# Rotary tables over the attention output's buffer, the conformer channel norm ahead of the pass, the third pass's final scaling in two portions

## What was changed

The rotary tables of passes two to four move from the first two blocks of `xcur` to the place of `yAt`, the attention output, within `gT`; those of pass one stay. The conformer convolution's wanted end moves from 6 to 34 us ahead of the pass, and its channel norm from 10 and 14 us behind the pass's start to 26 and 20 us ahead of it, for passes two to four. The final scaling of pass three is made in two portions: blocks 4 to 7 about the end of the pass, blocks 0 to 3 some 34 us later, in pass four.

```diff
-    cosT = fixed([HT], F32, xcur.off)
-    sinT = fixed([HT], F32, xcur.off + 4096)
...
+    ROPE = [[fixed([HT], F32, o + i * 4096) for i in range(2)] for o in (xcur.off, R1 + 8192)]
...
+        cosT, sinT = ROPE[1 if H else 0]
...
-        def final_unit(c0, n):
+        def final_unit(c0, n, js=range(8)):
             cs = slice(c0, c0 + n)
-            rs = stat_rstd(n2[("y", c0)].all(), 1.0 / D, f32t((n,)))
-            for j in range(8):
+            if js[0] in (0, 4) and ("rs", c0) not in n2:
+                n2[("rs", c0)] = stat_rstd(n2[("y", c0)].all(), 1.0 / D, f32t((n,)))
+            rs = n2[("rs", c0)]
+            for j in js:
...
-                unit(d0 + (38 + max(c0 + PART, NB) * 0.0371 + 1 + c0 * 0.001 if last else 73 + c0 / NB), lambda c0=c0: final_unit(c0, PART))
+                if last:
+                    unit(d0 + 38 + max(c0 + PART, NB) * 0.0371 + 1 + c0 * 0.001, lambda c0=c0: final_unit(c0, PART))
+                else:
+                    unit(d0 + 76 + c0 / NB, lambda c0=c0: final_unit(c0, PART, (4, 5, 6, 7)))
+                    unit(d0 + 110 + 8 * c0 / NB, lambda c0=c0: final_unit(c0, PART, (0, 1, 2, 3)))
...
-            v0, v1 = c0 + 30, T["qkv"] - 6
+            v0, v1 = c0 + 30, T["qkv"] - 34
...
-                unit(T["qkv"] + 10 + 4 * b, lambda b=b: cln_unit(b))
+                unit(T["qkv"] - 26 + 6 * b, lambda b=b: cln_unit(b))
```

## The computation

```python
for l in range(2):
    xn = rmsnorm(x, norm_mix[l])
    z_a, z_b, q, k, v, z_d, z_g = split(xn @ w_in[l])
    y_a = u * (tril(w_s) @ layernorm(v_a) + b_s)               # u, v_a = split(gelu(z_a)), chunks of 128
    y_b = silu(layernorm(conv31(a * sigmoid(gate)) + b_dw))    # a, gate = split(z_b): conformer
    y_c = window_attention(rotary(q, cos, sin), rotary(k, cos, sin), v, sinks)   # window 128
    y_d = b * conv3(c * h)                                     # b, c, h = split(z_d): short convolution
    merged = sum(sigmoid(z_g[n]) * (y[n] @ w_branch[l, n]) for n in range(4))
    x = x + merged @ w_out[l]
    gate, up = split(rmsnorm(x, norm_ffn[l]) @ w_gate_up[l])
    x = x + (silu(gate) * up) @ w_down[l]
return rmsnorm(x, norm_final)
```

## Baseline

| what | us |
|---|---|
| median of 3 runs | 2442.73 |
| lowest and highest run | 2442.15, 2808.71 |
| the profiled execution | 2442.41 |
| its span, slowest core | 2441.4 |
| spans of the eight cores | 2431.3 to 2441.4 |
| TensorE matmul busy | 2377.3 (97%) |
| VectorE busy | 1475.7 (60%) |
| ScalarE busy | 861.9 (35%) |
| GpSimd busy | 456.7 (19%) |
| DMA, mean rate | 91 GB/s |

### Profiler output for the unedited kernel

One profiled execution on the slowest core, in us unless ns is written; L12 is line 12 of the kernel. 1 busy time (PEld: TensorE's weight loads), 2 busy tenths in 40 slices (PEclk: granted clock), 3 DMA queues, 4 the chain that ended last, 5 costly groups with the idle time before them and its releaser, 6 DMA issues.

```text
span 2441.4 us, 35545 instructions; the slowest of 8 cores (2431.3 to 2441.4 us)
## 1 busy us (share of the span) xinstructions
PE 2377.3 (97%) x12170; PEld 1113.5 (46%) x12170; DVE 1475.7 (60%) x2433; ACT 861.9 (35%) x1760; POOL 456.7 (19%) x519
## 2 busy tenths in 40 slices
PE   6999999999999999999999999999999899999998
PEld 2444444444444444444444444444444344444445
DVE  5287433899758543499939644379975764332213
ACT  3166443311135444412115554331114554331112
POOL 0041333000014234100002233400000333320000
PEclk9999999999999999999999999999999899999999
DMA  7122448433552337643364234844336324453433
GB/s 166 36 50 53 78 96 194 81 71 69 119 121 47 66 59 154 147 86 69 77 145 80 53 69 105 190 75 81 60 70 131 82 53 79 92 136 66 77 60 93
DMA packets 51217, 221.97 MB, mean 91 GB/s; under 512 B 4960, under 2 KB 9312, under 8 KB 40416
## 3 DMA queue, kind: packets, MB, share of 16 engines
q0 software_dynamic: 26640, 163.59, 37.6%
q1 hardware_dynamic: 24400, 56.10, 6.8%
HBM read 366.47 MB, written 16.78 MB: 157 GB/s over the span
## 4 chain that ended last, share of the span: by engine, by line
PE 92%; DVE 3%; DMA 3%; issue 1%; ACT 0%; POOL 0%; SPq 0%; DVEq 0%; ACTq 0%; POOLq 0%
PE psum L789 91%; DVE arena L859 1%; PE psum L793 1%; DMA y<-arena 1%; DVE arena L842 1%; DMA arena<-x 1%; DVE arena L865 1%; DMA arena<-rope 1%; DVE arena L852 0%; DMA arena<-win 0%; ACT arena L825 0%; POOL arena L842 0%; SPq L877 0%; ACT arena L831 0%; DVE arena L1029 0%
## 5 line engine op out<-in xcount | busy, mean ns | idle before, releaser
L789 PE MATMUL psum<-arena 128*128 128x512 bf16 (+3 forms) x11674 | 2359.9, 364 | 56.9 <-ACT arena L825 19.8
L789 PEld LDWEIGHTS psum<-arena 128*128 128x128 bf16 (+1 forms) x11674 | 1084.7, 99 | 1317.0 <-issue 123.5
L825 ACT ACTIVATE arena<-psum 128x512 f32<-128x512 f32 (+1 forms) x536 | 318.6, 598 | 933.9 <-PE psum L789 933.1
L859 DVE SCALAR_TENSOR_TENSOR arena<-arena 128x1024 f32<-128x1024 bf16 (+4 forms) x664 | 625.5, 983 | 29.6 <-ACT arena L825 21.5
L859 DVE SCALAR_TENSOR_TENSOR arena<-arena,psum 128x512 f32<-128x512 f32 (+1 forms) x288 | 196.3, 686 | 377.6 <-PE psum L789 342.6
L842 POOL TENSOR_TENSOR arena<-arena 128x512 bf16<-128x512 f32 (+1 forms) x264 | 331.5, 1262 | 480.6 <-DVE arena L859 401.9
L825 ACT ACTIVATE arena<-arena 128x512 bf16<-128x512 f32 (+6 forms) x386 | 208.0, 577 | 326.1 <-DVE arena L842 160.7
L842 DVE TENSOR_TENSOR arena<-psum,arena 128x512 bf16<-128x512 f32 (+1 forms) x288 | 193.4, 686 | 154.1 <-PE psum L789 138.8
L842 DVE TENSOR_TENSOR arena<-arena,psum 128x512 f32<-128x512 f32 (+2 forms) x100 | 66.2, 662 | 173.7 <-PE psum L789 172.3
L825 ACT ACTIVATE arena<-psum,arena 128x192 bf16<-128x192 f32 (+5 forms) x286 | 122.2, 439 | 82.1 <-PE psum L789 59.2
L831 ACT COPY arena<-psum 128x1024 bf16<-128x1024 bf16 (+2 forms) x108 | 83.3, 774 | 158.3 <-PE psum L789 108.7
(11 more groups left out here) (21 smaller groups left out, 224.6 us busy)
## 6 DMA issues: line engine op xcount, KB each, us to landing
arena<-wgu POOLq DMA_DIRECT2D x44, 1024.0 KB, 7.5
arena<-win POOLq DMA_DIRECT2D x48, 768.0 KB, 6.4
arena<-win POOLq DMA_DIRECT2D x27, 1024.0 KB, 9.9
arena<-wdn POOLq DMA_DIRECT2D x32, 704.0 KB, 6.0
arena<-x SPq DMA_DIRECT2D x24, 512.0 KB, 8.5
arena<-wbr POOLq DMA_DIRECT2D x16, 768.0 KB, 8.9
arena<-wout POOLq DMA_DIRECT2D x8, 1024.0 KB, 13.4
xmid<-arena SPq DMA_DIRECT2D x16, 512.0 KB, 8.5
```

The source lines that it names most:

```text
L789: return ((lambda: nc.tensor.matmul(o.ap, lhsT=l.ap, rhs=r.ap, start=start, stop=stop)), [l, r], [o])
L825: return nc.scalar.activation(out=o.ap, in_=i.ap, func=func, **kw)
L859: vec("dve", o, nel(a), lambda: nc.vector.scalar_tensor_tensor(out=o.ap, in0=a.ap, scalar=(sc.ap if isinstance(sc, Ref) else sc), in1=b.ap ...
```

## A guess before measuring

The prediction took TensorE, busy 2377.3 of 2441.4 us, to bound the kernel nearly everywhere. With 10 us back in pass four and some 7 in passes two and three, 2442.7 - 17 gave about 2425 us, range 2414 to 2438 us.

## On the chip

Change in run time: -0.65%.

| | before | changed |
|---|---|---|
| median of all 6 runs, us | 2443.64 | 2428.74 |
| median without the runs at a lowered clock, us | 2442.73 | 2427.22 |
| ratio, 95% interval | | 0.9935, 0.9921 to 0.9948 |
| the profiled execution, us | 2442.41 | 2429.16 |
| its span, slowest core, us | 2441.4 | 2428.1 |

The kernel became 0.65% faster, 15 to 16 us. In some executions of each of the six kernels shown here a die ran at a lowered mean clock, for a time 2 to 18% longer, and these are left out of every ratio and, from here on, of every median.

What follows compares the result with a forecast made beforehand.

Steps and rivals of the forecast that it cites:

- The sign: Whole kernel: faster, from 2442.7 to about 2425 us; chance of a time within 2% 0.96.
- the place: Starts of passes two, three and four: TensorE's idle time and lower-clock stretches, 12.4 us in pass four, 9.9 in the others.
- the main mechanism: Pass starts: table load leaves the final scaling's shadow; roughly 12.5 us of channel norm per pass moves into the down projection.
- the split of the sum between the passes: Pass starts: 10 us back of 12.4 in pass four, some 7 of 9.9 in passes two and three.
- Pass four: 10 us expected back: Start of pass four: 9.4 us of TensorE idle and about 3.0 us of clock lost, 10 of 12.4 us expected back.
- both causes: Start of pass four: late tables, VectorE waiting 7.05 us; at each start, roughly 12.5 us of channel norm on VectorE.
- Passes two and three: 7 us expected back: Their starts: 2.6 us idle plus 1.6 of clock, and 2.8 plus 2.9; some 7 of 9.9 us expected back.
- The slower case: Starts of passes two to four: tables late, norm crowds conv taps on VectorE; about 2460 us; slower by over 2%: 0.02.

## Afterwards

### Why the prediction was right, and which of its terms were mis-sized

The forecast was 2425 us, a gain of 17 us; the kernel took 2427.22 us, a gain of 15.5 us by the medians and 0.65% by the ratio. The sign, the place and the main mechanism held; the split of the sum between the passes did not. That the total came out so close is partly luck: pass four gave 2.2 us more than its term, passes two and three 3.8 us less than theirs.

**The main cause: the rotary tables of pass four no longer wait for the final scaling's stores.** With nothing but the tables moved, the start of pass four took 252.5 us in place of 260.0, and the kernel 2434.41 us against 2445.10 us of the kernel before beside it (ratio 0.9956). With the norm alone moved, VectorE waited 20.75 us for the tables, TensorE stood still for 17.88 us, and the kernel gained nothing (2447.13 us). In the kernel before, the two table loads were issued at 1890.81 us, after the sixteen stores, which had been issued from 1864.27 us on, and landed 15.9 to 16.7 us later; in the changed kernel they are issued at 1860.17 us, ahead of the stores, and land in 4.6 to 5.4 us. So the shared buffer cost twice: it held the issue back, and the loads then met other transfers in the DMA engines. These were the stores, and the weight loads even more: from 1892 to 1902 us the weight loads' queue took 83.6% of the engines and the queue of stores and tables 13.9%. The Trainium skill ("DMA: Bandwidth & Descriptors", section "Queues, rings and completion order") states that each DMA engine consumes the descriptors of a queue in ring order. By that, a load issued behind sixteen stores pays for what is left of them; the two landing times agree with it, but don't single the stores out, since on another core the second table landed 16 us after the last store had.

**Pass four: 10 us expected back, 12.2 measured.** The prediction took 9.4 us of idle time and 3.0 us of clock from one stretch of 20 us. Nearly all came back: on the slowest core, waits of TensorE fell from 12.5 to 4.1 us over 120 us of trace, and the lost clock, 4.2 us with the stretch next to it, went to zero. It took two of the three parts: the tables alone gave 7.5 us, for then VectorE, busy 19.75 of 20 us, became the limit; the channel norm ahead of the pass gave another 5.5 us, and the portions took 0.8 us back. The prediction named both causes and didn't say what each would bring. They don't pay each by itself: the norm ahead of the pass, with the tables where they were, made this start 6.1 us longer, because the norm's work had been filling the wait for the tables, and the stores, and with them the tables' load, then began some 9 us later in the pass.

**Passes two and three: 7 us expected back, 3.2 measured (1.9 and 1.3).** This is the term that was mis-sized. The step behind it was that VectorE, nearly full at these starts, held TensorE up because of the norm, so that with the norm gone most of the idle time (2.6 and 2.8 us) and of the lost clock (1.6 and 2.9 us) would return. The norm left, and the waits stayed. TensorE's waits from 680 to 800 us, on the slowest core, before:

```profile
PE psum L789 <- DVE arena L842: 2.7, 3, 1.8
PE psum L789 <- DVE arena L859: 1.4, 2, 1.0
PE psum L789 <- ACT arena L831: 0.4, 1, 0.4
```

and after:

```profile
PE psum L788 <- DVE arena L841: 2.6, 3, 1.5
PE psum L788 <- DVE arena L1105: 1.2, 1, 1.2
PE psum L792 <- DVE arena L851: 0.5, 1, 0.5
```

4.5 us against 4.3. On the cores whose traces hold every matmul, TensorE's idle time in the whole start went from 4.7 to 4.9 us to 4.4 us in pass two, and rose from 5.0 to 5.2 us to 6.0 or 6.1 us in pass three. VectorE's timeline of the changed kernel, in pass two, shows what holds TensorE there:

```profile
735.32 1.29 DVE L841 TENSOR_TENSOR arena<-psum,arena 128x512 f32<-128x512 f32 x2
736.52 1.65 DVE L864 COPY arena<-arena 64x512 bf16<-64x512 bf16 x2
738.18 1.29 DVE L841 TENSOR_TENSOR arena<-psum,arena 128x512 f32<-128x512 f32 x2
739.39 1.64 DVE L864 COPY arena<-arena 64x512 bf16<-64x512 bf16 x2
```

Each unit of queries costs VectorE two multiplications by the tables and two copies, 738.18 - 735.32 = 2.86 us. TensorE needs nine matmuls for it, about 1.9 us at the 0.213 us of one in the same stretch:

```profile
748.20 10.85 PE L788 MATMUL psum<-arena 128*128 128x512 bf16 x51 [0.22 <-DVE arena L841]
```

So this stretch is bound by VectorE with or without the norm.

What did come back is mostly clock, and less of it than the 1.6 and 2.9 us of the sum, which were read from the slowest core's stretches at 0.91 and 0.83. Before, five of the eight cores showed a lowered clock in each of the two stretches and three were free of it. In pass two the cores at 0.91 took 239.7 to 240.0 us for the start against 238.8 us at 1.00, so it cost 0.9 to 1.2 us; in pass three those at 0.83 took 259.9 to 260.0 us against 257.5 to 257.6 us, so it cost 2.3 to 2.5 us. In the changed kernel no core shows a lowered clock at the start of pass two, and all eight took 237.9 us, 0.9 us less than the free ones before. At the start of pass three six cores are free of it and took 258.0 to 258.1 us, 0.5 us more than the free ones before; the other two, the slowest core among them, show it later (0.84 from 1360 us on) and took 259.4 and 260.9 us. So in pass three the earlier norm paid through the clock alone, and not on every core. The tables alone, which leave the norm where it was, confirm it: four cores at 1.00 took 257.6 us, the other four 258.9 to 259.9 us.

**The slower case did not come.** It was that the table loads, bound in their new place to the end of the down projection, land too late in all three passes. In passes two and three they are indeed issued some 45 to 56 us later than before (pass two: 695.78 us against 639.95 and 649.44), but no engine waits for them, and they land in at most 8.0 us. The convolution taps on VectorE did not suffer from the earlier end either: the rest of passes two and three took 320.1 and 340.1 us in both kernels.

**The final scaling in two portions** was not given a term of its own in the sum, and needs none: with tables and norm moved, the scaling in one piece gave 247.0 us at the start of pass four and the portions 247.8 us.

### What to carry to other kernels

When a load is late, look at what lies under its destination and what that buffer's last reader waits for; a store as last reader cost twice here, in an issue 30 us later and a landing in 16 us in place of 5. Two waits that end at nearly the same place are not to be added: take the later one away first, and price the other by what is left, since work that fills someone else's wait is free until that wait is gone. Before moving work off a full engine, divide what stays by the unit: if it still takes longer per unit than the engine it feeds, as here 2.86 us against 1.9 us, the wait stays.

### What the runs showed of the hardware

- On the slowest core the time to landing of the same loads ran from 4.6 us, issued ahead of the stores, to 16.7 us behind them, and to 23.7 us on another core. The DMA engines' share was 0.78 while the early ones landed (1860 to 1866 us, changed kernel) and 0.93 while the late ones were under way (1890 to 1908 us, kernel before).
- TensorE's granted clock didn't follow its busy time over 20 us: in the 20 us from 740 us on, one core was busy 17.37 us at 0.91 and another 17.27 us at 1.00 before, and the second 16.84 us at 1.00 after.
- Removing the wait for the tables and VectorE's surplus made the cores alike: the start of pass four took 257.1 to 262.3 us on the eight cores before, and 247.8 us on all eight after.
